# Sample rows of four token-major sections by plain products of the raw weights, and another order at the start of the kernel

## The chip, the cores and the metric

One NeuronCore of a Trainium2 chip runs the whole kernel. The metric is the device time of one execution in microseconds (us); lower is better. The engines are named as in the profile: PE (TensorE; PEld is its weight load), ACT (ScalarE), DVE (VectorE), POOL (GpSimd), and SP, which here only issues transfers.

## The reference, cut to what matters

Two layers of a streaming encoder are computed in float32 for two groups that share the weights: 512 prompt rows and 32 sample rows, each of 1024 values. The change touches the input projections of the two mixers, `h = xn @ w_in` with `xn = rmsnorm(x, norm_mix)`:

```python
def rmsnorm(x, g, eps=1e-6):
    xf = x.astype(F32)
    y = xf * lax.rsqrt(jnp.mean(xf * xf, axis=-1, keepdims=True) + eps) * g.astype(F32)
    return y.astype(x.dtype)
...
    h = jnp.einsum('btd,de->bte', xn, w_in)
    a_q, a_f, a_i, a_g, b_q, b_k, b_v, b_g, b_lr = split_cols(h, AB_SIZES)
...
    h = jnp.einsum('btd,de->bte', xn, w_in)
    c_q, c_k, c_v, c_f, d_q, d_k, d_v, d_iq, d_ik, d_iw = split_cols(h, CD_SIZES)
```

Four groups of columns of `h` are wanted with tokens on the partitions ("token-major"): `a_i` and `b_v` in layer 0 (512 columns each), `d_v, d_iq, d_ik, d_iw` together with `c_f` in layer 1 (460 columns), and there `c_v` (512 columns).

## The kernel before, in words

Tokens are kept as `xT[128, 8, 544]`: 8 tiles (k) of the model width on the partitions, 512 prompt and 32 sample tokens side by side. A float32 product is made of three passes of the format fp32r: an operand is split into hi and lo, and hi*hi, hi*lo and lo*hi are added up. Weights come in chunks of 128x1024 values (512 KB) through a ring of four slots (`SLOTS`): SP loads chunk c into `w_raw` (`load`), ACT writes `w_hi` (`hi(c)`), POOL writes `w_lo` (`lo(c)`), PE multiplies. `load(c)` waits until POOL has split chunk c-4 (`lo_done`). `hi(c)` waits for its landing and until PE is through with chunk c-4 (`chunk_done`). ACT calls `ahead(c)` in its own fixed program order, which makes the splits up to c+2 (`LEAD`). Every engine has one order, written out by hand, and a semaphore wait holds back all that stands behind it.

An ordinary chunk is a `job`: 48 products of 272 columns (L1176) into a pair of PSUM banks. Jobs take the two pairs (banks 0,1 and 2,3) in turn; `wait_pair(j)` holds PE until the reader of job j-2 has freed the pair (`frees`, `pair_free0` and `pair_free1`).

A token-major section is four chunks, of two k each, with the tokens as stationary operand and 512 (or 460) weight columns moving; the prompt tiles fill banks 4 to 7, a bank per 128 tokens. Its first chunk is called 0, C_BV, C_M1 and C_CV. After the last chunk come four tiles one by one, and ACT copies each out. The 32 sample rows are a fifth tile in a bank of the section's pair. In layer 0 they take three products per k (L1233, L1391, form 128*32). In layer 1 hi and lo of the rows are put side by side as 64 stationary columns (`pair_rows`), which makes two products per k (L1430); ACT copies the lower half out (`copy_rest`) and one product with `ident_r` adds it (`add_rest`, L1382).

Around the sections: `norm` makes the sums of squares on PE (L1275, L1279), `rms` makes the scales from them on ACT (L748 to L759). `low_rank` (L1224) makes 16 plain float32 products of 272 columns, four at a time on four groups of 32 array columns. Right behind section 0 stand the products of `("gk", 0)` (L1466), which is job 3, and wait for the pair that section 0, job 1, has used. Behind C_M1 stand the jobs of C_CK[0] and C_CK[1] (C_M1 + 4 and + 5), and behind the second one the turning of the indexer's keys (L1605), which waits for ACT's copies at L1114; between the section and those copies ACT makes the split of C_M1 + 6.

Of the kernel before, what the change touches and what calls it, by code (L numbers as in the profile page):

```python
# [59 lines left out]
def build(nc, I, O):  # L60
# [168 lines left out]
    with ExitStack() as ctx:  # L229
# [18 lines left out]
        rest_sb = oh[0:TS, 0, 0:512]  # L248
        rows2 = ol[:, KT - 1, 0:KT * 2 * TS].rearrange("p (k t) -> p k t", k=KT)
        ident_r = sb("ident_r", [TS, TS], F32R)  # L250
# [26 lines left out]
        rest_copied, rest_added, rows_paired = sem("rest_copied"), sem("rest_added"), sem("rows_paired")  # L277
# [91 lines left out]
        lrT = gate[:, 1, :]  # L369
        m0_only = sb("m0_only", [P, BH * BDK + P + T // 2])[:, :]  # L370
# [101 lines left out]
        SECTIONS = [C_M1, C_CV]  # L472
# [101 lines left out]
        def _(pool):  # L574
# [60 lines left out]
            for c in range(C_LR):  # L635
                halves_lo(c)
# [37 lines left out]
        def _(act):  # L674
# [15 lines left out]
            def first_x():  # L690
# [7 lines left out]

                def x_hi(k):
                    act.wait_ge(xc_dve, max(2, k + 1))  # L700
                    act.activation(oh[:, k, :], xT[:, k, :], ACT.Copy, scale=pc("mix0", k)).then_inc(raw_hi, 1)
# [7 lines left out]
                act.wait_ge(x_turned, 3)  # L709
                act.activation(xT[:, 1, 0:TP], ps[:, 1, :], ACT.Copy).then_inc(xc_act, 1)  # L710
                act.wait_ge(s_part, 2)
                act.wait_ge(xc_act, 1)
# [3 lines left out]
                for q in range(1, SLOTS):  # L716
                    hi(q)
                    x_hi(2 * q)
# [5 lines left out]

            def pair_rows(n):

                act.wait_ge(s_nl, KT * (n + 1))
                for x, at in ((xh, 0), (xl, TS)):
                    act.activation(rows2[:, :, at:at + TS], x[:, :, TP:T], ACT.Copy).then_inc(rows_paired, 1)
# [161 lines left out]
            def copy_rest(c0, N):  # L891

                act.activation(rest_sb[:, 0:N], ps[TS:2 * TS, 2 * (jof[c0] % 2), 0:N], ACT.Copy).then_inc(rest_copied, 1)

            def wait_rest(c0):
                act.wait_ge(rest_added, SECTIONS.index(c0) + 1)

# [7 lines left out]
            def take_rest(c0, N):  # L905
                act.wait_ge(tile_done, NT * TM.index(c0) + 1)
                copy_rest(c0, N)
# [7 lines left out]
            def take_sample_values(c0, v0):  # L915

                act.wait_ge(tile_done, NT * TM.index(c0) + 1)
                act.activation(val[0:TS, NT, v0:v0 + 512], ps[0:TS, 2 * (jof[c0] % 2), :], ACT.Copy, scale=rcol[0:TS, NT:NT + 1])\
                   .then_inc(frees(c0), 1)
# [13 lines left out]
            act.wait_ge(s_const, 3)  # L933
            act.activation(ident_r[:, :], ident[0:TS, 0:TS], ACT.Copy).then_inc(rest_copied, 1)
            ahead(C_BV + 3 - LEAD + 1)
            take_sample_values(C_BV, AH * ADV)
            take_values(C_BV, AH * ADV, rcol)
# [140 lines left out]
            pair_rows(2)  # L1078
# [4 lines left out]
            take_rest(C_M1, TBW)  # L1083
            for i in range(NT + 1):
                m, b = (P, 4 + i) if i < NT else (TS, 2 * (jof[C_M1] % 2))
                if i == NT:
                    wait_rest(C_M1)
# [772 lines left out]
        def _(dve):  # L1860
# [62 lines left out]
            def add_back(n, c0):  # L1923
# [25 lines left out]
                if n < 4:  # L1949
                    rest(KT - 1)  # L1950
# [506 lines left out]
```

## Time and profile before

| | us |
|---|---|
| median of 3 runs | 1413.3 |
| lowest, highest | 1408.51, 1417.63 |
| the profiled execution | 1411.63 |
| its span, first to last instruction | 1409.8 |
| PE busy in it | 1382.7 |
| ACT, DVE, POOL busy | 556.5, 581.5, 591.9 |

The span starts with the first instruction; start times below count from there. A matmul's busy time includes its way through the array, so consecutive ones overlap and their cost is the distance of their starts.

### The profile page before, as it was taken

What the parts mean: (1) busy time and instruction counts of PE and PEld (TensorE: products, weight loads), DVE (VectorE), ACT (ScalarE), POOL (GpSimd) and SP (SyncE); (2) the same over time, 40 slices, a digit from 0 to 9 for tenths busy, and PEclk for the clock granted to TensorE, in tenths of its full rate; (3) what the DMA queues carried; (4) which work ended last, traced back from release to release, by engine and by line L of the source; (5) the groups of instructions that cost most, each with busy time, mean ns of one, the idle gap of its engine ahead of it and who ended that gap; (6) DMA issues with size and microseconds to landing.
All of it is one profiled execution on the core that took longest, in us unless ns stands there. A gap on an engine that the chain in (4) does not pass through costs nothing.

```text
span 1409.8 us, 27237 instructions
## 1 busy us (share of the span) xinstructions
PE 1382.7 (98%) x11018; PEld 1306.4 (93%) x11022; DVE 581.5 (41%) x1074; ACT 556.5 (39%) x901; POOL 591.9 (42%) x309
## 2 busy tenths in 40 slices
PE   9999999999999999999999999999999999999997
PEld 7888889999999999999988778778999999999997
DVE  5545565463321332123416966654632112311334
ACT  5546657344422333122464344344543224321223
POOL 4332222336453344434444375564344434443442
PEclk9999999999999999999999999999999999999999
DMA  6321221333333233322333322111233322332221
GB/s 183 91 75 50 65 65 53 106 90 90 89 105 89 75 87 107 88 62 71 88 91 87 76 92 68 49 31 31 68 96 91 105 62 87 89 105 75 82 67 64
DMA packets 206118, 114.39 MB, mean 81 GB/s; under 512 B 16548, under 2 KB 200792, under 8 KB 206040
## 3 DMA queue, kind: packets, MB, share of 16 engines
q1 hardware_dynamic: 200640, 109.39, 27.2%
q10 hardware_dynamic: 5400, 3.89, 0.9%
q8 instruction: 58, 0.95, 0.3%
q14 instruction: 20, 0.16, 0.0%
HBM read 107.30 MB, written 5.96 MB: 80 GB/s over the span
## 4 chain that ended last, share of the span: by engine, by line
PE 90%; DVE 5%; ACT 2%; issue 2%; DMA 0%; ACTq 0%; DVEq 0%
PE ps L1176 66%; PE ps L1419 3%; PE ps L1339 3%; DVE arena L2099 2%; PE ps L1233 2%; PE ps L1391 2%; PE ps L1368 2%; PE ps L1354 2%; PE ps L1735 2%; PE ps L1691 1%; PE ps L1703 1%; PE ps L1481 1%; PE ps L1430 0%; ACT arena L878 0%; PE ps L1727 0%
## 5 line engine op out<-in xcount | busy, mean ns | idle before, releaser
L611 POOL TENSOR_TENSOR w_lo<-w_raw,w_hi 128x1024 fp32r<-128x1024 f32 x197 | 489.7, 2489 | 694.2 <-ACT w_hi L688 694.2
L1176 PE MATMUL ps<-x_hi,w_hi 128*128 128x272 f32 x1792 | 373.3, 289 | 2.4 <-DVE arena L2076 2.0
L1176 PE MATMUL ps<-x_hi,w_lo 128*128 128x272 f32 x1792 | 370.9, 288 | 0.0
L1176 PE MATMUL ps<-x_lo,w_hi 128*128 128x272 f32 x1792 | 369.4, 288 | 0.0
L1176 PEld LDWEIGHTS ps<-x_hi,w_hi 128*128 128x128 f32 x1792 | 281.5, 188 | 6.9 <-issue 6.0
L1176 PEld LDWEIGHTS ps<-x_lo,w_hi 128*128 128x128 f32 x1792 | 281.6, 189 | 0.0
L1176 PEld LDWEIGHTS ps<-x_hi,w_lo 128*128 128x128 f32 x1792 | 279.7, 189 | 0.0
L688 ACT ACTIVATE w_hi<-w_raw 128x1024 fp32r<-128x1024 f32 x201 | 210.3, 1050 | 156.9 <-PE ps L1176 138.6
L1176 PE MATMUL ps<-o_hi,w_hi 128*128 128x272 f32 x864 | 179.2, 289 | 0.2 <-DVE xT L1942 0.2
L1176 PE MATMUL ps<-o_hi,w_lo 128*128 128x272 f32 x864 | 178.8, 288 | 0.0
L1176 PE MATMUL ps<-o_lo,w_hi 128*128 128x272 f32 x864 | 178.2, 288 | 0.0
L1176 PEld LDWEIGHTS ps<-o_hi,w_hi 128*128 128x128 f32 x864 | 135.8, 188 | 0.8 <-issue 0.7
L1176 PEld LDWEIGHTS ps<-o_lo,w_hi 128*128 128x128 f32 x864 | 135.8, 188 | 0.0
L1176 PEld LDWEIGHTS ps<-o_hi,w_lo 128*128 128x128 f32 x864 | 134.9, 189 | 0.0
L785 ACT ACTIVATE o_hi<-arena 128x544 f32 x44 | 29.0, 659 | 197.2 <-DVE arena L1978 197.2
L1971 DVE TENSOR_TENSOR arena<-ps,rstd 128x544 f32<-128x544 f32 x44 | 31.9, 725 | 160.3 <-PE ps L1176 151.9
L781 ACT ACTIVATE arena<-arena 128x544 f32<-128x544 f32 x44 | 29.0, 660 | 169.4 <-DVE arena L1971 169.4
L1993 DVE TENSOR_TENSOR xT<-ps,xT 128x544 f32 x32 | 23.2, 725 | 163.0 <-PE ps L1176 163.0
L585 POOL TENSOR_SCALAR arena<-arena,small 128x384 f32<-128x384 f32 (+4 forms) x50 | 53.9, 1091 | 74.0 <-DVE small L2309 74.0
L1978 DVE TENSOR_TENSOR arena<-arena,ps 128x544 f32<-128x544 f32 x44 | 31.7, 721 | 126.2 <-PE ps L1176 126.0
L1981 DVE TENSOR_TENSOR o_lo<-arena,o_hi 128x544 f32 x44 | 31.9, 725 | 42.4 <-ACT o_hi L785 42.4
L1973 DVE TENSOR_TENSOR arena<-arena 128x544 f32<-128x544 f32 x44 | 33.8, 768 | 37.3 <-ACT arena L781 37.3
(325 smaller groups left out, 1748.7 us busy)
## 6 DMA issues: line engine op xcount, KB each, us to landing
w_raw<-in_ffn_w_in SPq DMA_DIRECT2D x88, 512.0 KB, 3.8
w_raw<-in_ffn_w_out SPq DMA_DIRECT2D x32, 512.0 KB, 3.8
w_raw<-in_ab_w_in SPq DMA_DIRECT2D x28, 512.0 KB, 3.8
w_raw<-in_cd_w_in SPq DMA_DIRECT2D x13, 512.0 KB, 3.7
w_raw<-in_ffn_w_out SPq DMA_DIRECT2D x16, 384.0 KB, 3.3
w_raw<-in_ab_w_out SPq DMA_DIRECT2D x8, 512.0 KB, 4.2
arena<-in_x_prompt SPq DMA_DIRECT2D x4, 512.0 KB, 7.4
w_raw<-in_cd_w_in SPq DMA_DIRECT2D x8, 256.0 KB, 3.7
```

What stands on the lines that cost most here:

```text
L585: ins = pool.tensor_scalar(p_, p_, rec[:, x % 4, j:j + 1], None, ALU.mult)
L611: pool.tensor_tensor(wl[:, s, :], raw[:, s, :], wh[:, s, :].bitcast(F32), ALU.subtract).then_inc(lo_done, 1)
L688: act.activation(wh[:, s, :], raw[:, s, :], ACT.Copy).then_inc(hi_done, 1)
L781: act.activation(fsig[:, k // 2, :], fg[:, k // 2, :], ACT.Sigmoid).then_inc(f_sig, 1)
L785: act.activation(oh[:, bass.ds(i * 2 + k // 2, 1), :], fh[:, k // 2:k // 2 + 1, :], ACT.Copy).then_inc(f_hi, 1)
L1176: mm = pe.matmul(ps[0:M, b + h, 0:HALF], w[:, s, k * M:(k + 1) * M], xs[x][:, k, h * HALF:(h + 1) * HALF], start=(begin and k == ks[0] and ...
L1339: mm = pe.matmul(ps[:, 7, 0:HALF], w[:, c % SLOTS, k * P:(k + 1) * P], (xh, xl)[x][:, k, h * HALF:(h + 1) * HALF], start=(k == 0 and a == ...
L1419: mm = pe.matmul(ps[:, 4 + i, 0:N], (xh, xl)[x][:, k, i * P:(i + 1) * P], w[:, s, kk * N:(kk + 1) * N], start=(k == 0 and a == 0), stop=(k ...
L1971: dve.tensor_tensor(two(fgk), pair(g), two(rstd[:, :]), ALU.mult).then_inc(frees(g), 1)
L1973: dve.tensor_tensor(fgk, fgk, fsig[:, k, :], ALU.mult).then_inc(f_mul, 1)
L1978: dve.tensor_tensor(two(fh[:, k, :]), two(fgk), pair(u), ALU.mult).then_inc(frees(u), 1)
L1981: dve.tensor_tensor(ol[:, hid, :], fh[:, k:k + 1, :], oh[:, hid, :].bitcast(F32), ALU.subtract)\
```

## The change

The sample rows of all four sections are now plain float32 products from `w_raw` itself, with `x * gamma` of the sample rows (`xs_m0`, `xs_m1`) as stationary operand. Four k run side by side on four groups of 32 array columns (`sample_parts`), once behind the section's second chunk and once ahead of the tiles of its last. ACT copies the 128 rows of partial sums out (`copy_parts`), and one plain product with `fold`, four identities of 32 below one another, adds them (`sample_sum`), behind the first tile. The sample result now stands in the second bank of the pair. A slot of `w_raw` that PE still has to read is not loaded again before PE is through with the section's second chunk (for the first two slots) or its last (for the other two): `PART_LOADS`. At the start of the kernel the first quarter of x is transposed ahead of the sample rows, odd k are copied out by ACT instead of DVE, and the first `norm` moves behind the third chunk and the second `sample_parts`.

```diff
-        SECTIONS = [C_M1, C_CV]
+        PART_LOADS = {c0 + q: c0 + (q | 1) for c0 in TM for q in range(4)}
+        gain = lambda name: par[:, prow[name]:prow[name] + KT].rearrange("p (k o) -> p k o", o=1).broadcast_to([P, KT, TS])
...
                 if c >= SLOTS or not isinstance(it, int):
                     sp.wait_ge(lo_done, c - SLOTS + 1 + 4 * it)
+                if isinstance(it, int) and c - SLOTS in PART_LOADS:
+                    sp.wait_ge(chunk_done, PART_LOADS[c - SLOTS] + 1)
...
-            for c in range(C_LR):
-                halves_lo(c)
+            halves_lo(0)
+            halves_lo(1)
+            pool.wait_ge(xc_dve, 2)
+            pool.wait_ge(s_part, 2)
+            pool.tensor_tensor(xs_m0, xT[:, :, TP:T], gain("mix0"), ALU.mult).then_inc(xs_gained, 1)
+            halves_lo(2)
+            halves_lo(3)
...
-            def take_values(c0, v0, rows):
+            def take_values(c0, v0):
 
                 for i in range(NT):
                     wait_tile(c0, i)
-                    act.activation(val[:, i, v0:v0 + 512], ps[:, 4 + i, :], ACT.Copy, scale=rows[:, i:i + 1]).then_inc(s_val, 1)
...
+                    act.activation(val[:, i, v0:v0 + 512], ps[:, 4 + i, :], ACT.Copy, scale=rcol[:, i:i + 1]).then_inc(s_val, 1)
+                    if i == 1:
+                        act.wait_ge(parts_added, TM.index(c0) + 1)
+                        act.activation(val[0:TS, NT, v0:v0 + 512], ps[0:TS, sample_bank(c0), :], ACT.Copy, scale=rcol[0:TS, NT:NT + 1])\
+                           .then_inc(frees(c0), 1)
 
             first_x()
+            copy_parts(0, parts_m0, 512)
             rms(0, 0)
-            take_sample_values(0, 0)
             ahead(C_LR)
-            take_values(0, 0, rcol)
+            take_values(0, 0)
...
-            pair_rows(2)
             hp[0] = C_M1 + LEAD
             for c in range(C_M1, C_M1 + 4):
                 ahead(c)
             rms(2, 2 * (jof["norm"] % 2))
-            take_rest(C_M1, TBW)
...
+            copy_parts(C_M1, parts_m1, TBW)
...
             keep_busy(6)
             pe.wait_ge(s_gam, 16)
             pe.transpose(ps[:, 2, 0:NG], gam_in, ident[0:NG, 0:NG]).then_inc(s_part, 1)
+            turn_in(0)
             pe.wait_ge(x_landed[NT], 16)
             for k in range(KT):
                 mm = pe.transpose(ps[:, 3, k * TS:(k + 1) * TS], xs_in[:, k * P:(k + 1) * P], ident[0:TS, 0:TS])
             mm.then_inc(x_turned, 1)
-            turn_in(0)
             keep_busy(2)
...
+            def sample_parts(c0, q, N):
+
+                xs = xs_m0 if c0 < C_M1 else xs_m1
+                for g in range(4):
+                    k = 2 * (q - 1) + g
+                    mm = pe.matmul(ps[BLK * g:BLK * (g + 1), 2 * (jof[c0] % 2), 0:N], xs[:, k, :],
+                                   raw[:, (c0 + k // 2) % SLOTS, (k % 2) * N:(k % 2 + 1) * N], start=(q == 1), stop=(q == KT // 2 - 1),
+                                   skip_group_check=True)
+                return mm
+
+            def sample_sum(c0, N):
+
+                n = TM.index(c0) + 1
+                pe.wait_ge(parts_copied, n)
+                pe.wait_ge(s_fold, 1)
+                pe.matmul(ps[0:TS, 2 * (jof[c0] % 2) + 1, 0:N], fold[:, :], (parts_m0 if c0 < C_M1 else parts_m1)[:, 0:N],
+                          start=True, stop=True).then_inc(parts_added, 1)
...
+                pe.wait_ge(hi_done, q + 1)
+                sample_parts(0, q, 512).then_inc(tile_done, 1)
+                pe.wait_ge(xc_dve, 5)
+                pe.wait_ge(xc_act, 4)
+                norm(0, 0)
                 pe.wait_ge(raw_lo, KT)
                 pe.wait_ge(lo_done, q + 1)
-                for i in [NT] + list(range(NT)):
+                for i in range(NT):
...
-                    if i == NT:
+                    if i == 0:
                         low_rank()
+                        sample_sum(0, 512)
                 mm.then_inc(chunk_done, 2)
...
-                    sample_rows(q).then_inc(chunk_done, 1)
+                            mm = tile(q, kk, i)
+                    if q == 1:
+                        wait_pair(jof[c0])
+                        pe.wait_ge(xs_gained, 2)
+                        mm = sample_parts(c0, q, N)
+                    mm.then_inc(chunk_done, 1)
```

On ACT, at the end of section 0, a row `w_hi<-w_raw` is a split (`raw_landed2` is the landing of chunk 6), L913 (now L919) copies a tile of values out, L918 (now L922) the sample rows. Before:

```order
L755 ACTIVATE rstd<-rstd 128x544 [waits act_s]
L759 ACTIVATE rcol<-rcol 128x4 [waits pair_free0]
L759 ACTIVATE rcol<-rcol 32x1
L918 ACTIVATE arena<-ps,rcol 32x512 [waits tile_done,rcol_done]
L688 ACTIVATE w_hi<-w_raw 128x1024 [waits chunk_done,raw_landed2]
L913 ACTIVATE arena<-ps,rcol 128x512 [waits tile_done] x3
L913 ACTIVATE arena<-ps,rcol 128x512 [waits chunk_done]
L688 ACTIVATE w_hi<-w_raw 128x1024 [waits chunk_done,raw_landed3]
L822 ACTIVATE arena<-arena 128x544 [waits pair_free1,unit_dve]
```

The same place now; the copy of the partial sums stands further up, ahead of `rms`:

```order
L764 ACTIVATE rstd<-rstd 128x544 [waits act_s]
L768 ACTIVATE rcol<-rcol 128x4 [waits pair_free0]
L768 ACTIVATE rcol<-rcol 32x1
L699 ACTIVATE w_hi<-w_raw 128x1024 [waits chunk_done,raw_landed2,rcol_done]
L919 ACTIVATE arena<-ps,rcol 128x512 [waits tile_done] x2
L922 ACTIVATE arena<-ps,rcol 32x512 [waits parts_added]
L919 ACTIVATE arena<-ps,rcol 128x512 [waits tile_done]
L919 ACTIVATE arena<-ps,rcol 128x512 [waits chunk_done]
L699 ACTIVATE w_hi<-w_raw 128x1024 [waits chunk_done,raw_landed3]
L831 ACTIVATE arena<-arena 128x544 [waits pair_free1,unit_dve]
```

The sample copy, which frees the pair, stood ahead of the split of chunk 6 and now stands behind it and two values. On PE the end of section 0 and what follows it reads now (L1475 is the product of `("gk", 0)`):

```order
L1249 MATMUL ps<-w_lo,o_hi 128x512
L1475 MATMUL ps<-arena,m0_only 128x272 [waits pair_free0,pair_free1,m0_in]
L1475 MATMUL ps<-arena,m0_only 128x272
L1177 MATMUL ps<-o_hi,w_hi 128x272 [waits pair_free0,lo_done]
L1177 MATMUL ps<-o_hi,w_hi 128x272
```

Its wait for both pairs is as it was; what comes ahead of the release on ACT has moved. On ACT in section C_M1 (`raw_landed1` and `raw_landed2` are the landings of C_M1 + 4 and C_M1 + 5), first before, then now:

```order
L688 ACTIVATE w_hi<-w_raw 128x1024 [waits chunk_done,raw_landed1]
L688 ACTIVATE w_hi<-w_raw 128x1024 [waits chunk_done,raw_landed2]
L748 ACT_TABLE_LOAD [waits s_const]
L748 ACTIVATE rstd<-ps,small 128x544 [waits ss_done]
L752 ACTIVATE rcol<-ps,small 128x4
L752 ACTIVATE rcol<-ps,small 32x1
L755 ACT_TABLE_LOAD
L755 ACTIVATE rstd<-rstd 128x544 [waits act_s]
L759 ACTIVATE rcol<-rcol 128x4 [waits pair_free0]
L759 ACTIVATE rcol<-rcol 32x1
L893 ACTIVATE o_hi<-ps 32x460 [waits tile_done,rcol_done]
```

```order
L699 ACTIVATE w_hi<-w_raw 128x1024 [waits chunk_done,raw_landed1]
L699 ACTIVATE w_hi<-w_raw 128x1024 [waits chunk_done,raw_landed2]
L757 ACT_TABLE_LOAD [waits s_const]
L757 ACTIVATE rstd<-ps,small 128x544 [waits ss_done]
L761 ACTIVATE rcol<-ps,small 128x4
L761 ACTIVATE rcol<-ps,small 32x1
L764 ACT_TABLE_LOAD
L764 ACTIVATE rstd<-rstd 128x544 [waits act_s]
L768 ACTIVATE rcol<-rcol 128x4 [waits pair_free0]
L768 ACTIVATE rcol<-rcol 32x1
L903 ACTIVATE parts_m1_51<-ps 128x460 [waits tile_done,rcol_done]
```

The order is the same, but L903 is what the product behind PE's first tile waits for, while L893 was wanted only behind the fourth. On SP the loads of C_M1 + 4 to C_M1 + 9 were one row that waited for `lo_done` alone; now:

```order
L524 DMA w_raw<-in_cd_w_in 128x2x452 [waits lo_done]
L524 DMA w_raw<-in_cd_w_in 128x2x8
L524 DMA w_raw<-in_cd_w_in 128x8x128 [waits chunk_done,lo_done] x4
L524 DMA w_raw<-in_cd_w_in 128x8x128 [waits lo_done] x2
L524 DMA w_raw<-in_cd_w_in 128x2x512 [waits lo_done] x4
```

Four loads behind each section now wait for PE.

## Rows read from the trace of the kernel before

**Rows 1.** The page: granted clock of PE in tenths, and the chain that ended last.
```profile
PEclk9999999999999999999999999999999999999999
PE 90%; DVE 5%; ACT 2%; issue 2%; DMA 0%; ACTq 0%; DVEq 0%
```

**Rows 2.** The longest waits of PE: us in total, times, longest.
```profile
PE ps L1354 <- DVE xT L2294: 4.0, 7, 1.5
```

**Rows 3.** Timeline of PE at the start: start us, us, instruction, count, idle before.
```profile
6.00 1.06 PE L1206 MATMUL ps<-ident,arena 32*128 32x32 f32 x8 [0.56 <-DMA arena<-in_x_sample]
7.00 1.97 PE L1198 MATMUL ps<-ident,arena 128*128 128x128 f32 x8
...
9.61 2.44 PE L1233 MATMUL ps<-w_hi,o_hi 128*128 128x512 f32 x5
11.88 1.04 PE L1198 MATMUL ps<-ident,arena 128*128 128x128 f32 x8
```

**Rows 4.** Loads of x, by line L536: durations, starts, time to landing.
```profile
L536 SPq DMA_DIRECT2D arena<-in_x_prompt x4: 455/468/475, 0.8 to 4.1; - x4
...
DMA to landing us min/median/max: 3.9/7.4/9.9
```

**Rows 5.** Timeline of PE at the end of section 0.
```profile
37.61 0.39 PE L1233 MATMUL ps<-w_lo,o_hi 128*32 128x512 f32 x1
37.93 2.04 PE L1224 MATMUL ps<-xT,w_raw 128*32 128x272 f32 x32
39.90 0.50 PE L1233 MATMUL ps<-w_hi,o_hi 128*128 128x512 f32 x1
40.24 0.40 PE L1233 MATMUL ps<-w_hi,o_lo 128*128 128x512 f32 x1
...
45.57 1.08 PE L1466 MATMUL ps<-arena,m_only 128*128 128x272 f32 x4
```

**Rows 6.** Timeline of ACT around the end of section 0.
```profile
40.30 1.04 ACT L688 ACTIVATE w_hi<-w_raw 128x1024 fp32r<-128x1024 f32 x1
...
45.77 0.69 ACT L913 ACTIVATE arena<-ps,rcol 128x512 f32<-128x512 f32 x1 [0.69 <-PE ps L1233]
46.36 1.05 ACT L688 ACTIVATE w_hi<-w_raw 128x1024 fp32r<-128x1024 f32 x1
```

**Rows 7.** Two loads issued back to back, by line L518 from 40 to 41 us.
```profile
L518 SPq DMA_DIRECT2D w_raw<-in_ab_w_in x2: 368/742/1117, 40.1 to 40.5; - x2
...
DMA to landing us min/median/max: 3.6/4.5/5.4
```

**Rows 8.** Timeline of PE in and behind section C_M1.
```profile
721.10 0.37 PE L1430 MATMUL ps<-w_hi,o_lo 128*64 128x460 f32 x1
...
721.94 0.36 PE L1419 MATMUL ps<-w_hi,x_hi 128*128 128x460 f32 x1
...
733.40 0.37 PE L1419 MATMUL ps<-w_lo,x_hi 128*128 128x460 f32 x1
...
734.02 0.39 PE L1176 MATMUL ps<-x_hi,w_hi 128*128 128x272 f32 x1
...
747.72 1.51 PE L1605 MATMUL ps<-ident,arena 128*64 128x128 f32 x10
```

**Rows 9.** Timeline of ACT in and behind section C_M1.
```profile
722.20 1.06 ACT L688 ACTIVATE w_hi<-w_raw 128x1024 fp32r<-128x1024 f32 x1 [6.83 <-PE ps L1430]
...
727.44 0.28 ACT L759 ACTIVATE rcol<-rcol 128x4 f32<-128x4 f32 x2
...
735.17 1.04 ACT L688 ACTIVATE w_hi<-w_raw 128x1024 fp32r<-128x1024 f32 x1
...
743.10 1.27 ACT L1114 ACTIVATE arena<-ps 128x256 f32<-128x256 f32 x4 [0.49 <-issue]
```

**Rows 10.** Timeline of ACT in section C_CV.
```profile
793.50 1.06 ACT L688 ACTIVATE w_hi<-w_raw 128x1024 fp32r<-128x1024 f32 x1 [5.37 <-PE ps L1430]
...
795.87 0.20 ACT L1128 ACTIVATE small<-small 128x1 f32<-128x1 f32 x1
```

More of the change, by code:

```diff
@@ L708, in first_x @@
                 hi(0)
-                act.wait_ge(x_turned, 3)
-                act.activation(xT[:, 1, 0:TP], ps[:, 1, :], ACT.Copy).then_inc(xc_act, 1)
+                x_copy(1)
                 act.wait_ge(s_part, 2)
-                act.wait_ge(xc_act, 1)
+                act.wait_ge(xc_dve, 2)
                 x_hi(1)
@@ L889, in head_hi, with copy_parts, sample_bank @@
                 act.activation(oh[:, unit(u)[2][e][3], :], osb, ACT.Copy).then_inc(o_hi, 1)
[L891 to L896, printed above, removed]
+            def copy_parts(c0, dst, N):
+                act.wait_ge(tile_done, NT * TM.index(c0) + 1)
+                act.activation(dst[:, 0:N], ps[:, 2 * (jof[c0] % 2), 0:N], ACT.Copy).then_inc(parts_copied, 1)
+            def sample_bank(c0):
+                return 2 * (jof[c0] % 2) + 1
             def wait_tile(c0, i):
@@ L932, in _ @@
             act.activation(cm[:, 4:12], cm[:, 4:12], ACT.Exp).then_inc(s_lb, 1)
-            act.wait_ge(s_const, 3)
-            act.activation(ident_r[:, :], ident[0:TS, 0:TS], ACT.Copy).then_inc(rest_copied, 1)
             ahead(C_BV + 3 - LEAD + 1)
-            take_sample_values(C_BV, AH * ADV)
-            take_values(C_BV, AH * ADV, rcol)
+            copy_parts(C_BV, parts_m0, 512)
+            take_values(C_BV, AH * ADV)
             for u in range(NU):
@@ L1082, in _ @@
             rms(2, 2 * (jof["norm"] % 2))
-            take_rest(C_M1, TBW)
-            for i in range(NT + 1):
-                m, b = (P, 4 + i) if i < NT else (TS, 2 * (jof[C_M1] % 2))
+            copy_parts(C_M1, parts_m1, TBW)
+            for i in [0, 1, NT, 2, 3]:
+                m, b = (P, 4 + i) if i < NT else (TS, sample_bank(C_M1))
                 if i == NT:
-                    wait_rest(C_M1)
+                    act.wait_ge(parts_added, TM.index(C_M1) + 1)
                 else:
@@ L1128, in _ @@
             act.activation(small[:, 111:112], eps_c, ACT.Exp)
-            take_rest(C_CV, CH * HD)
-            for i in range(NT + 1):
-                m, b = (P, 4 + i) if i < NT else (TS, 2 * (jof[C_CV] % 2))
+            copy_parts(C_CV, parts_m1, CH * HD)
+            for i in [0, 1, NT, 2, 3]:
+                m, b = (P, 4 + i) if i < NT else (TS, sample_bank(C_CV))
                 if i == NT:
-                    wait_rest(C_CV)
+                    act.wait_ge(parts_added, TM.index(C_CV) + 1)
                 else:
@@ L1398, in second_section @@
                         for i in range(NT):
-                            product(q, kk, i)
-                    if q == 0:
+                            mm = product(q, kk, i)
+                    if q == 1:
                         wait_pair(jof[C_BV])
-                    for kk in range(2):
-                        mm = product(q, kk, NT)
+                        mm = sample_parts(C_BV, q, 512)
                     mm.then_inc(chunk_done, 1)
@@ L1406, in second_section @@
                 pe.wait_ge(lo_done, C_BV + q + 1)
-                for i in [NT] + list(range(NT)):
+                sample_parts(C_BV, q, 512).then_inc(tile_done, 1)
+                for i in range(NT):
                     for kk in range(2):
@@ L1421, in tile @@
                     return mm
-                def sample_rows(q):
-                    s = (c0 + q) % SLOTS
-                    if q == 0:
-                        wait_pair(jof[c0])
-                        pe.wait_ge(rows_paired, 2)
-                    for kk in range(2):
-                        for w in (wh, wl):
-                            mm = pe.matmul(ps[0:2 * TS, 2 * (jof[c0] % 2), 0:N], rows2[:, 2 * q + kk, :], w[:, s, kk * N:(kk + 1) * N],
-                                           start=(q + kk == 0 and w is wh), stop=(2 * q + kk == KT - 1 and w is wl))
-                    return mm
                 for q in range(KT // 2 - 1):
```

94 lines of the change are left out of this document (43 added, 51 removed).

## The prediction

> **What bounds the kernel now.** I read the page first: PE makes 90% of the chain that ended last, and its granted clock is full in every slice [rows 1]. Its list of waits is short, and the longest single one is 1.5 us [rows 2]. So a product taken away is worth its distance to the next start, and anything new that PE waits for is paid in full. That sets two questions: how much PE work goes, and who can now keep PE waiting. For the first I read the timeline of PE at the places of the change; for the second the diff, the orders of ACT and SP, and the timeline of ACT at the same places. I sum against the profiled execution, 1411.63 us with a span of 1409.8; the median of the runs, 1413.3, is 1.7 us above it.
>
> **PE work removed and added.** A product of 512 columns costs 0.232 us (23 steps from 40.24 to 45.57 [rows 5]). One of 460 columns costs 0.21 (four from 721.10 to 721.94 [rows 8]). What a new group of four plain products costs is shown by `low_rank`: 16 plain products of 272 columns, four side by side, run from 37.93 to 39.90, which is 0.49 us for a group of four; the whole passage from 37.61 to 40.24 holds besides them two ordinary products, so that 2.63 - 0.46 - 1.97 = 0.20 is left for changing over [rows 5]. With 512 columns a group is then 0.49 x 512/272 + 0.20 = 1.12 us, with 460 columns 1.03. The product with `fold` is a single plain one and takes as long as a group. Each section makes two groups and one such product.
> - Section 0: 24 x 0.232 = 5.57 go, 3 x 1.12 = 3.36 come: -2.2. The same for C_BV: -2.2.
> - C_M1: 16 x 0.21 = 3.36 and `add_rest` with its changeover (733.61 to 734.02, 0.41 [rows 8]) go, 3 x 1.03 = 3.09 come: -0.7. C_CV: 16 x 0.232 + 0.41 = 4.12 go, 3.36 come: -0.8.
> The sum is -5.9. If the four products of a group ran one after the other, a group would take 4 x 0.92 and the eight groups 22 us more; `low_rank` does not do so.
>
> **The start.** The first quarter of x was issued at 0.8, and the shortest landing of the four took 3.9 us, which puts it at 4.7 [rows 4]; the sample rows let PE go on only at 6.00 [rows 3]. The transposes of x can now fill that idle stretch, so the first large product starts some 0.6 us earlier than 9.61, and one of the five that ran at 0.43 us (9.61 to 11.88 for five [rows 3]) goes, worth 0.2 more than counted. I take -0.8, between 0 and -0.8 if the clock rises no sooner, and down to -2.5 if it rises with the earlier work. The copies that move to ACT and the reduction for `fold` lie on engines that PE does not wait for there; they cost nothing unless ACT falls some 5 us behind. Together: -6.7.
>
> **Wait 1, behind section 0, the largest.** Before, the slot of chunk 6 was loaded as soon as POOL had split chunk 2, and the split of chunk 6 ran on ACT at 40.30, well ahead of the section's end [rows 6]. Now the load of chunk 6 waits until PE is through with the whole section. ACT meets the split of chunk 6 in `ahead(C_LR)`, behind `rms` and ahead of `take_values`, and stands there. Queued behind it are the copies of values and the sample copy, and it is the sample copy that frees the pair for which the products of `("gk", 0)` wait, right behind the section. So PE ends the section and then waits for: last product to issue 0.2, landing 3.7 (3.6 is the shorter one of a pair [rows 7]), split 1.04, two value copies at 0.59 apart (45.77 to 46.36), sample copy 0.69 [rows 6]. That is 6.8 us; with the landing between 3.6 and 4.5 it is 6.7 to 7.6. The other three loads queued behind this one on SP (chunks 7 to 9) come later too, but their work starts behind `("gk", 0)`, which moves with the wait: ACT is then as far behind PE as before. What is late next is the copy of the partial sums of C_BV: ACT's chain arrives there about 0.15 us behind PE. I add that.
>
> **Wait 2, inside C_M1.** C_M1 + 4 and C_M1 + 5 are now loaded when PE is through with C_M1 + 1, not earlier. ACT makes both splits, then `rms`, then the copy that the product with `fold` waits for behind the first tile. Counted from the end of C_M1 + 1: issue 0.2, second landing 0.4 + 5.4 (the longer one of the pair issued at 40.1 and 40.5 [rows 7]), from the split's start to the end of `rms` 5.5 (722.20 to 727.72 [rows 9]), copy 0.6: 12.1 us. PE is there after 24 x 0.21 + 1.03 + 6 x 0.21 = 7.3. The wait is 4.8 us, and 3.0 if the second load lands as soon after its issue as the first (0.4 + 3.6).
>
> **Wait 3, inside C_CV.** The same with less on ACT: 0.2 + 5.8, split to small activation 2.6 (793.50 to 796.07 [rows 10]), copy 0.7: 9.3, against PE's 5.57 + 1.12 + 1.39 = 8.1. That is 1.2, or nothing with the early landing. In C_BV ACT has no such chain between split and copy, so no wait of this kind.
>
> **The clock.** After the two waits PE has been idle for 6.8 and 4.8 us. The trace has no idle stretch of such length except at the start, and what follows there runs at 1.2 GHz: transposes 0.21 us apart against 0.11 later, products 0.43 against 0.23, from 6.00 until 11.88 [rows 3], though the clock row is full. After the idle stretch of 1.5 us [rows 2] products ran at full pace. The first wait is over four times as long as that, so I take it as the start's case: 5.9 us at half pace lose 2.9 us. For the second I take none. The bounds are 0 for both and 2.9 for both.
> The Trainium skill, TensorE: Matmul & The Clock Gate, Part 1, says that the idle array is throttled to half its clock and that only sustained work lifts this. By that rule the first wait costs more than its length; by the middle of this trace alone it would not, and the forecast would be 2.9 us lower.
>
> **Sum.** -6.7 + 6.8 + 0.15 + 4.8 + 1.2 = +6.2, and +2.9 for the clock: +9.1. The profiled execution would take 1420.7, and the median of runs about **1422 us**, 0.6% more than before. About 1% is what a measurement of this kernel can tell from no change, so this is most likely "within 1%".
>
> **Rivals.**
> - The clock stays up after wait 1: 1413.3 + 6.2 = 1419.5. For it: the granted clock never left full in the page. Against: nor did it at the start, where the paces were halved. 0.20.
> - It falls after wait 2 as well: 1422 + 2.9 = 1425. For it: 4.8 us is three times the longest idle stretch that ran on at full pace. 0.13.
> - A further wait behind C_M1. ACT's split of C_M1 + 6 stands ahead of the copies of L1114 and now waits for a load issued at the section's end: it moves from 1.15 (735.17 less 734.02) to 3.9 us behind it. The copies ended at 744.4 and would then end at 747.1, PE comes for them at 747.72 [rows 8, 9]. The slack is 0.6 us; a late landing gives a wait of 1 to 3 us: 1425. 0.08.
> - The other side: wait 1 does not reach PE, because ACT gets to the sample copy before it stands still. Then the sum is -6.7 + 0.15 + 4.8 + 1.2 = -0.6: 1413. It decides by one thing, whether the pair is freed ahead of the split of chunk 6. The order of ACT says that it is not. 0.07. If the loads land so early that waits 2 and 3 go too, 1407: 0.03.
> - The four products of a group are not side by side: +22, 1444. It would also be the case in which the change does not do what it says. Against it stands `low_rank`. 0.03.
> The forecast itself has 0.46.
>
> **Numbers.** Faster by over 1% would be under 1399, which no case but a lucky measurement gives: 0.02. Slower by over 1% would be over 1427.4: the last rival, and part of the three with further waits, 0.11. Within 1%: 0.87. The range goes from 1410 (the clock stays up and the start gains more, or the measured median is low, as single runs of before lie 1408.5 to 1417.6) to 1430 (both clocks and a late landing).
>
> **What the profile of the changed kernel would show.** Right: PE idle for 6 to 8 us ahead of the `("gk", 0)` products, released by ACT's sample copy, with ACT waiting just before for a landing of `w_raw`; PE idle for 3 to 5 us ahead of the `fold` product in C_M1, released by ACT's copy of the partial sums; products behind the first at half their pace; groups of four plain products taking about 1.1 us. Wrong: the sample copy ahead of the split on ACT's timeline, sample groups of over 2 us, or products behind the waits at the old pace. The prediction fails by size if landings of loads issued together take other times than the pair I used, since all three waits hang on them.

## The result, and the profile after

The changed kernel took 1422.75 us in the median of 4 runs (1421.57 to 1424.02), the kernel before 1412.28 us in the median of 4 beside them (1408.51 to 1417.63). The ratio is 1.0081, 95% interval 1.0064 to 1.0097: slower, by less than 1%. The profiled execution took 1421.65 us with a span of 1419.8, which is 10.0 us over both numbers of before.

Where a group of rows is named in brackets, the same view of the kernel before stands there. The page, granted clock of PE in tenths and the chain that ended last [rows 1]:
```profile
PEclk9999999999999999999999999999999999999999
PE 88%; DVE 6%; ACT 2%; issue 2%; DMA 1%; ACTq 0%; DVEq 0%; POOL 0%; SPq 0%; POOLq 0%
```
The page hardly shows the change: the clock row is full again. The list of PE's waits shows it [rows 2]: us in total, times, longest.
```profile
PE ps L1475 <- issue: 7.0, 1, 7.0
PE ps L1242 <- ACT parts_m L903: 4.9, 2, 4.4
PE ps L1548 <- DVE arena L2112: 4.2, 5, 1.2
```
Two lines are new and stand on top. Where they lie, the timeline of PE at the end of section 0 shows [rows 5]:
```profile
42.48 0.40 PE L1249 MATMUL ps<-w_lo,o_hi 128*128 128x512 f32 x1
49.91 2.15 PE L1475 MATMUL ps<-arena,m_only 128*128 128x272 f32 x4 [7.03 <-issue]
51.47 1.04 PE L1177 MATMUL ps<-o_hi,w_hi 128*128 128x272 f32 x2
```
"issue" means that the profile shows nothing that the product waited for in these 7.03 us. The timeline of ACT shows what it was [rows 6]:
```profile
47.04 1.06 ACT L699 ACTIVATE w_hi<-w_raw 128x1024 fp32r<-128x1024 f32 x1 [9.76 <-issue]
48.01 1.25 ACT L919 ACTIVATE arena<-ps,rcol 128x512 f32<-128x512 f32 x2
49.15 0.66 ACT L922 ACTIVATE arena<-ps,rcol 32x512 f32<-32x512 f32 x1
```
and the four loads issued from 42 to 45 us, duration, starts, time to landing [rows 7]:
```profile
L524 SPq DMA_DIRECT2D w_raw<-in_ab_w_in x4: 368/476/884, 43.0 to 44.5; - x4
...
DMA to landing us min/median/max: 4.0/5.3/6.5
```
PE ends the section at 42.7 (42.48 and one pitch of 0.23). Only then is chunk 6 loaded (43.0), it lands 4.0 later, ACT splits it from 47.04, makes two value copies, and the sample copy of L922 ends at 49.81, 0.1 us ahead of PE. The second wait, on PE and on ACT in C_M1 [rows 8, 9]:
```profile
731.46 0.98 PE L1232 MATMUL ps<-w_raw,xs_m 128*32 128x460 f32 x8
732.36 0.47 PE L1436 MATMUL ps<-w_hi,x_hi 128*128 128x460 f32 x1
...
738.29 1.74 PE L1242 MATMUL ps<-parts_m,fold 128*32 128x460 f32 x2 [4.41 <-ACT parts_m L903]
739.96 0.75 PE L1436 MATMUL ps<-w_hi,x_hi 128*128 128x460 f32 x1
740.51 0.59 PE L1436 MATMUL ps<-w_hi,x_lo 128*128 128x460 f32 x1
...
745.68 0.41 PE L1177 MATMUL ps<-x_hi,w_hi 128*128 128x272 f32 x2
```
```profile
730.27 1.06 ACT L699 ACTIVATE w_hi<-w_raw 128x1024 fp32r<-128x1024 f32 x1 [12.94 <-DMA w_raw<-in_cd_w_in]
732.13 1.06 ACT L699 ACTIVATE w_hi<-w_raw 128x1024 fp32r<-128x1024 f32 x1 [0.79 <-DMA w_raw<-in_cd_w_in]
733.20 1.28 ACT L757 ACT_TABLE_LOAD   x1
...
737.68 0.55 ACT L903 ACTIVATE parts_m<-ps 128x460 f32<-128x460 f32 x1
```
Two landings, two splits and `rms` stand ahead of the copy. Behind the wait the tile products follow each other at 0.38 us, not at 0.21 (from 740.51 to 743.96), and the product with `fold` takes 1.67. The groups of four last 0.90 us here (731.46 to 732.36). The third wait is short:
```profile
812.96 1.04 PE L1242 MATMUL ps<-parts_m,fold 128*32 128x512 f32 x2 [0.44 <-ACT parts_m L903]
```
Last, the granted clock by stretches, the column ahead of the last two (stretch, its length, then busy us of PE, PEld, DVE, ACT and POOL, clock, DMA share, GB/s):
```profile
50.00:55.00 5.00, 5.00 (x20) 4.53 (x21) 0.78 (x1) 3.79 (x6) 2.90 (x2) 0.54 0.37 116
55.00:60.00 5.00, 5.00 (x43) 5.00 (x42) 3.31 (x3) 3.68 (x4) 2.51 (x1) 1.00 0.01 2
...
740.00:750.00 10.00, 10.00 (x54) 9.32 (x54) 0.26 (x2) 3.23 (x9) 0.00 (x0) 0.80 0.32 84
```
With PE busy throughout, the granted clock is 0.54 of full speed in the 5 us behind the first wait, so 1.2 GHz nearly all the time, and 0.80 in the 10 us from 740. A slice of the page is 35 us wide and rounds this away. The same view of the kernel **before** holds such a stretch too:
```profile
905.00:910.00 5.00, 5.00 (x23) 3.56 (x23) 3.17 (x10) 1.99 (x6) 0.76 (x1) 0.66 0.39 105
```

**The ledger.** Where the changed kernel's products start, less where those of before start, read on both timelines of PE (us; the predicted column is that of the prediction's terms, summed by place):

| place | before | after | gained or lost there | predicted |
|---|---|---|---|---|
| end of section 0 | 45.57 | 42.70 | -2.87 | -3.0 |
| first product of `("gk", 0)` | 45.57 | 49.91 | +7.21 | +6.8 |
| C_BV starts | 58.52 | 65.11 | +2.25 | +2.9 |
| C_BV ends | 86.20 | 90.92 | -1.87 | -2.05 |
| C_M1 starts | 708.21 | 713.17 | +0.24 | 0 |
| C_M1 ends | 734.02 | 745.68 | +6.70 | +4.1 |
| C_CV starts | 780.35 | 791.91 | -0.10 | 0 |
| C_CV ends | 806.60 | 818.21 | +0.05 | +0.4 |
| PE behind 915 | 915.34 | 925.44 | -1.51 | 0 |
| end of span | 1409.8 | 1419.8 | -0.1 | 0 |

The sum is +10.0 against a predicted +9.15 (given as +9.1). The -1.51 is no gain: it is the stretch of before at 905 to 910 with a clock of 0.66, which the profile of after doesn't have.

### The profile page after: what moved, and what is told of

Same layout as the page of the kernel before. It is cut to its first block, busy times and chain, and to the rows that moved or that the text cites. A ratio compares the mean times of both kernels' runs of the same rounds, so it can differ in the third digit from the quotient of the medians.

```text
span 1419.8 us, 27244 instructions
## 1 busy us (share of the span) xinstructions
PE 1380.4 (97%) x11012; PEld 1298.6 (91%) x11012; DVE 584.8 (41%) x1074; ACT 557.4 (39%) x903; POOL 594.8 (42%) x310
## 4 chain that ended last, share of the span: by engine, by line
PE 88%; DVE 6%; ACT 2%; issue 2%; DMA 1%; ACTq 0%; DVEq 0%; POOL 0%; SPq 0%; POOLq 0%
PE ps L1177 66%; PE ps L1361 3%; PE ps L1436 2%; DVE arena L2112 2%; PE ps L1390 2%; PE ps L1406 2%; PE ps L1744 2%; PE ps L1376 1%; PE ps L1700 1%; PE ps L1249 1%; PE ps L1712 1%; DMA w_raw<-in_cd_w_in 1%; PE ps L1490 1%; DVE o_lo L1887 0%; PE ps L1232 0%
```

## The experiments

My theory after the result: the PE work is saved as priced, and the loss is the two waits, each followed by a stretch at 1.2 GHz. The rivals: the order of copies and not the loads makes the wait; the clock falls for some other reason; a gain of PE work is given back anyway. Four kernels test the waits, by removing either and both, and by moving a copy; a fifth puts the late loads alone into the kernel before. All are edits of the kernel after, unless said otherwise, and each is compared with the kernel before on the same chip. Gains are given by these ratios; by the medians alone e1 gains 9.2 us and e3 is 5.9 us faster than the kernel before.

### e1: the third and fourth load of a section released by the sample group

```diff
                 if isinstance(it, int) and c - SLOTS in PART_LOADS:
-                    sp.wait_ge(chunk_done, PART_LOADS[c - SLOTS] + 1)
+                    last_c = PART_LOADS[c - SLOTS]
+                    if last_c - 3 in TM:
+                        sp.wait_ge(tile_done, NT * TM.index(last_c - 3) + 1)
+                    else:
+                        sp.wait_ge(chunk_done, last_c + 1)
```


> One edit of the kernel after: the loads that reuse the third and fourth slot of a section with a part of the sample product wait until the last group of four plain products of that section is done, not until the section's last chunk is done. In the changed kernel the first of these loads was issued at 42.96 us, with the end of section 0, and landed at 46.97; the groups of section 0 end near 32 us. My theory: wait 1 (7.0 us of PE ahead of the query-key product) is the landing of these loads plus the split and the copies behind it, so with loads issued some 10 us earlier the wait disappears or shrinks to under 1 us, and with it the slower clock behind it (another 2.3 us); waits 2 (4.4 us) and 3 (0.4 us) stay. That gives 1422.75 - 7.0 - 2.3 = 1413.5 us, with 1412 to 1416 allowed for a small rest of the wait. Rival A, the wait is the order of the copies on ACT (fold copy, split, values) and not the loads: no more than 1 us is won, 1421 to 1423. Rival B, the clock behind the wait falls for another reason than the wait: 1415.7, with half pace still to be seen after the section.

Measured: 1413.51 us (11 runs), ratio to before 1.0026 (1.0016 to 1.0037). The wait is gone. The timeline of PE, and ACT ahead of it:
```profile
42.88 0.40 PE L1253 MATMUL ps<-w_lo,o_hi 128*128 128x512 f32 x1
43.12 1.08 PE L1479 MATMUL ps<-arena,m_only 128*128 128x272 f32 x4
```
```profile
37.72 1.06 ACT L703 ACTIVATE w_hi<-w_raw 128x1024 fp32r<-128x1024 f32 x1
...
41.12 0.67 ACT L926 ACTIVATE arena<-ps,rcol 32x512 f32<-32x512 f32 x1
```
The first of these loads is issued at 32.6 instead of 43.0, its split runs at 37.72, and the sample copy is done at 41.8, ahead of the section's end. The order on ACT is unchanged, so rival A falls. From 40 to 60 us the clock is 1.00, and C_M1 shows the wait of 4.4 us as before. The edit is worth 0.55% (1.0081 to 1.0026), about 8 us, with 9.3 expected; the spans of the two profiled executions differ by 8.8.

### e2: the copy of the partial sums earlier in ACT's queue

```diff
-            for c in range(C_M1, C_M1 + 4):
+            for c in range(C_M1, C_M1 + 2):
                 ahead(c)
             rms(2, 2 * (jof["norm"] % 2))
+            ahead(C_M1 + 2)
             copy_parts(C_M1, parts_m1, TBW)
+            ahead(C_M1 + 3)
...
-            for c in range(C_CV, C_CV + 4):
+            for c in range(C_CV, C_CV + 3):
...
             copy_parts(C_CV, parts_m1, CH * HD)
+            ahead(C_CV + 3)
```


> One edit of the kernel after, on ACT's queue alone: in C_M1 the copy of the sample parts is placed ahead of the fourth split made in advance, with the third behind the second norm, and in C_CV ahead of the fourth as well. My theory: wait 2 (4.4 us of PE ahead of the fold product in C_M1) and wait 3 (0.4 us) are ACT's, which finishes splits queued ahead of the copy; with the order turned both go, and with wait 2 the slower clock behind it (about 2.5 us): 1422.75 - 4.4 - 0.4 - 2.5 = 1415.5 us. Wait 1 stays at 7.0 us. Rival: the splits that now come later are themselves what PE waits for next, so the wait moves to the first tile of the next section: 1420 to 1423. Between them, 1418, if the wait goes and the clock's share doesn't.

Measured: 1415.26 us (10 runs), ratio 1.0028 (1.0017 to 1.0040). Waits 2 and 3 are gone, wait 1 is still 7.0 us. PE in C_M1:
```profile
734.22 0.36 PE L1439 MATMUL ps<-w_lo,x_hi 128*128 128x460 f32 x1
734.51 0.96 PE L1245 MATMUL ps<-parts_m,fold 128*32 128x460 f32 x2
735.40 0.47 PE L1439 MATMUL ps<-w_hi,x_hi 128*128 128x460 f32 x1
```
The fold product takes 0.89 instead of 1.67, and the clock of 740 to 750 is 1.00. What is late next is nothing that PE waits for. The edit won 0.53%, 7.5 us, with 7.3 expected.

### e3: both edits

> The edits of the two kernels before this one together: the loads of the third and fourth slot released by the sample groups, and the copy of the sample parts earlier on ACT. My theory is additive: 1413.5 + 1415.5 - 1422.75 = 1406.3 us, which is 6 us under the kernel before (1412.3), the 5.9 us of PE work and 0.8 us of start that the change was priced to save without its waits. Rival: the gain of PE work is given back later (a stage that waits for DMA or for another engine takes it up): no faster than the kernel before, 1411 to 1413.

Measured: 1405.76 us (10 runs), ratio 0.9966 (0.9955 to 0.9976): faster than the kernel before by 4.8 us by the ratio and 5.9 by the medians, and the fastest kernel of this study. The two edits add up. The list of PE's waits begins with an old one:
```profile
PE ps L1555 <- DVE arena L2119: 4.1, 5, 1.2
```
Its timeline also gives the price of the work without any wait in it. Less before, the end of section 0 stands at -2.43, the end of C_BV at -4.33 (so C_BV gives 1.90), C_M1 takes 25.37 instead of 25.81 and C_CV 25.81 instead of 26.25 (0.44 each).

### e4: only the sample copy ahead of the split

```diff
             copy_parts(0, parts_m0, 512)
...
+            act.wait_ge(parts_added, 1)
+            act.activation(val[0:TS, NT, 0:512], ps[0:TS, sample_bank(0), :], ACT.Copy, scale=rcol[0:TS, NT:NT + 1])\
+               .then_inc(frees(0), 1)
```
(placed ahead of the split of chunk 6, with the same copy left out of `take_values` for section 0)

> One edit of the kernel after: in section 0 ACT's copy of the sample's values stands ahead of the first split of the query-key section, so that the pair of banks comes free before the loaded weights are split; the tile values stay behind the split. Loads are released as in the kernel after. The PE wait of 7.0 us in the kernel after ended with this copy. Main theory: the landing of the released loads (46.97 us) is the root, so the direct wait of the query-key product shrinks to nearly nothing (0 to 1 us, since it only needs the pair), but the split of the sixth chunk still ends near 50 us, and the section behind waits for it or for its low half: the sum of PE's waits up to C_BV falls by less than half of 7.0, and the time by 0 to 4 us, 1419 to 1423. Rival: PE needs nothing of that split for long enough, and the wait goes outright with its slower clock: 1413.5 us.

Measured: 1421.11 us (4 runs), ratio 1.0075 (1.0058 to 1.0092), no more than 0.6 per mille from the kernel after. The wait at the query-key product is gone and comes back 35 us later, ahead of C_BV's fold product:
```profile
42.36 0.40 PE L1252 MATMUL ps<-w_lo,o_hi 128*128 128x512 f32 x1
42.59 1.08 PE L1478 MATMUL ps<-arena,m_only 128*128 128x272 f32 x4
...
77.44 0.40 PE L1409 MATMUL ps<-w_lo,o_hi 128*128 128x512 f32 x1
81.88 1.92 PE L1245 MATMUL ps<-arena,fold 128*32 128x512 f32 x2 [4.04 <-ACT arena L903]
```
PE runs ahead of ACT by what it no longer waits, and ACT, held up by the same landing (its split still starts at 46.63), is met late at the next thing that PE needs of it. Between the two places ACT is not busy all the time, it waits for DVE and DVE for it: from ACT's L831 to the copy L903 this chain takes 30.4 us (50.82 to 81.25). It starts 3.2 us later than in the kernel before (47.64), while PE is 3.0 us earlier. The fold product, 1.84 us long, shows the half pace again. At the start of C_BV this kernel is 8.8 us ahead of the kernel after, at its end 1.1. So the root of wait 1 is the release of the loads, and the copy was only the place where it showed.

### e6: the waits of the loads alone, in the kernel before

```diff
+        PART_LOADS = {c0 + q: c0 + (q | 1) for c0 in TM for q in range(4)}
...
+                if isinstance(it, int) and c - SLOTS in PART_LOADS:
+                    sp.wait_ge(chunk_done, PART_LOADS[c - SLOTS] + 1)
```


> The kernel before (its sample rows computed as before, from halves) with one thing of the change alone: a load that reuses the third or fourth slot of a token-major section waits until the section's last chunk is done, the first and second until its second chunk is done. What this edit computes is unchanged. Theory one (mine): the late release costs PE time only where ACT is made to hold the pair of banks behind the loaded weights' split; here ACT copies the sample values of section 0 ahead of that split, so the query-key product starts with the end of section 0 (45.6 us), and what stays is an ACT chain some 6 us late, seen as waits of 1 to 3 us in all for low halves in C_BV: 1413 to 1416 us. Theory two: the late release costs its full wait whatever the order on ACT, 6.8 us plus 2.3 us of clock: 1421.

Measured: 1413.35 us (11 runs), ratio 1.0018 (1.0009 to 1.0027), against 1411.75 of before. PE's waits from 40 to 90 us are small:
```profile
PE ps L1394 <- DVE arena L2056: 0.8, 1, 0.8
PE ps L1179 <- POOL w_lo L614: 0.5, 1, 0.5
```
Theory one holds. The late release by itself costs 1.6 us by the medians and 2.5 by the ratio. Its price of 7 us comes with what the changed kernel makes PE need of ACT behind the split of what is loaded late: the sample copy in section 0 and, once that is out of the way, the copy of the partial sums in C_BV (e4).

### e5, e7, e8, e9: is the clock's fall caused by the idle time?

Here PE gets idle products (the identity with itself, read by nothing) to do while it waits; the waits stay as long. In e5 34 of them stand ahead of the query-key product of the kernel after:
```diff
+            wait_freed(pe, C_LR)
+            for _ in range(34):
+                pe.matmul(ps[:, 0, 0:P], ident[:, :], ident[:, :], start=True, stop=True)
```


> The kernel after with 34 idle products added (128x128 plain products of the identity with itself into a free bank, that nothing reads), between section 0 and the query-key product, where PE waited 7.0 us. They take no wait away: the product behind them still needs ACT's copy. In the kernel after the granted clock was 0.89 in 40 to 50, 0.54 in 50 to 55 us, and the 96 job products and 4 products behind the wait took 15.2 us instead of 12.95 before. My theory: the slower clock is caused by PE having nothing to do, so with PE kept busy the granted clock stays at 1.00 through 40 to 60 us, section C_BV begins 2.2 to 2.5 us earlier, and the time is 1422.75 - 2.3 = 1420.4 us; wait 2 and its clock stay. Rival: the longer time behind the wait is not the clock but the jobs waiting for the late loads (their low halves), and then nothing changes, 1422.8, or the idle products overrun the wait and it gets slower.

In e7 it is 22 of them, in the kernel e1, ahead of the fold product of C_M1:
```diff
                     if i == 0:
+                        if c0 == C_M1:
+                            for _ in range(22):
+                                pe.matmul(ps[:, 2 * (jof[c0] % 2) + 1, 0:P], ident[:, :], ident[:, :], start=True, stop=True)
                         sample_sum(c0, N)
```


> The kernel e1 (1413.51 us, wait 1 gone, wait 2 of 4.4 us left) with 22 idle products added (128x128 plain products of the identity into the bank that the fold product fills anew behind them), in C_M1 between the first tile and the fold product, where PE waits. The wait's length stays. My theory: the clock behind wait 2 costs 2.2 to 2.5 us (18 tile products took 5.72 us instead of 3.79, and the fold product 1.67 instead of 0.96), and is caused by the idle time: with PE busy the time is 1413.5 - 2.5 = 1411.0 us, 1410.5 to 1411.5. Rival: a wait of 4.4 us alone does not lower the clock, it lags from elsewhere: 1413.5.

Measured: e5 1422.82 us (4 runs, 1420.67 to 1425.98), where 1420.4 was expected; e7 1413.46 (12 runs), where 1411.0 was expected and e1 had 1413.51. By the medians both are misses, with nothing won, as the rivals had it (1422.8 and 1413.5). The traces say otherwise for the place itself. In e5 the query-key product starts at 50.30, 0.4 later than in the kernel after, yet C_BV starts at 63.25, 1.86 earlier, and the clock is full; but another stretch has half the clock:
```profile
50.00:60.00 10.00, 10.00 (x80) 9.84 (x79) 4.76 (x4) 7.20 (x9) 5.84 (x3) 1.00 0.19 57
150.00:160.00 10.00, 9.94 (x73) 8.45 (x65) 4.58 (x12) 7.10 (x20) 2.38 (x1) 0.50 0.01 3
```
From 153 to 163 us this execution loses 4.5 us against that of the kernel after. In e7, whose profiled execution was among its fastest (1410.93; the lowest is 1410.86), the end of C_M1 comes 2.8 us earlier than in e1, and the fold product behind the idle products takes 0.88:
```profile
724.19 5.07 PE L1471 MATMUL ps<-ident 128*128 128x128 f32 x44
729.20 0.96 PE L1246 MATMUL ps<-parts_m,fold 128*32 128x460 f32 x2
730.08 0.48 PE L1440 MATMUL ps<-w_hi,x_hi 128*128 128x460 f32 x1
```
The twelve times of e7 fall apart: five from 1410.9 to 1411.6, one of 1412.6, six from 1414.3 to 1418.7. e8 has idle products at both places, and e9 is the kernel after without an edit, for the comparison on one chip.

> The kernel after with idle products at both places: 31 instead of 34 between section 0 and the query-key product (34 overran the wait by 0.4 us), and 22 in C_M1 ahead of the fold product; they compute nothing that is read. In the two kernels that had one of them, the trace showed full clock where the half pace had been (C_BV 1.86 us earlier, and the end of C_M1 2.77 us earlier), but the medians did not move, because a half-rate stretch stood elsewhere (granted clock 0.50 in 150 to 160 us in the one) or in several of the timed executions (the twelve times of the other fall into 1410.9 to 1411.6 and 1414.3 to 1418.7). Theory one: these other stretches come by chance in any kernel, the cost of the idle time is real; then the lowest times of this kernel lie at 1422.75 - 2.2 - 2.5 = 1418 us, those of the kernel after near 1421.6, and the median at 1418 to 1420.5. Theory two: idle products buy nothing, the half-rate time is only moved to a later place: median 1422 to 1423 like the kernel after.

> The kernel after without any edit, to be compared with the one before it on the same chip and to see how its times scatter: 1421.5 to 1424.1 in four executions so far. Theory one (half-rate stretches elsewhere come by chance in any kernel): about 1422.7, with some executions 2 to 5 us above the rest, and a median 2 to 4.5 us above the kernel with idle products. Theory two: within 1 us of that kernel.

Measured: e8 1419.24 us (6 runs: 1416.74, 1417.43, 1417.91, 1420.57, 1422.63, 1424.39), e9 1421.67 (6 runs: four from 1421.19 to 1421.98, two of 1424.9). The lowest times differ by 4.45 us, with 3.6 to 4.7 expected; the medians differ by 2.4, with 2 to 4.5 expected, and the intervals of the two ratios still touch (1.0041 to 1.0072 and 1.0068 to 1.0097). In the profiled execution of e8, its slowest, the clock is full behind both waits and low elsewhere:
```profile
50.00:60.00 10.00, 10.00 (x79) 9.88 (x79) 5.47 (x5) 7.09 (x8) 5.92 (x3) 1.00 0.19 56
...
150.00:160.00 10.00, 9.94 (x77) 8.48 (x70) 3.96 (x8) 7.07 (x20) 2.37 (x1) 0.56 0.06 16
...
910.00:920.00 10.00, 9.01 (x48) 6.40 (x47) 4.67 (x15) 3.21 (x8) 4.77 (x3) 0.82 0.21 54
```
That of e9 has 1.00 in both of these late stretches. What follows: the half pace right behind each wait is caused by PE standing idle, which was shown at both places, and twice at each (clock 0.54 to 1.00 behind wait 1 in e5 and e8, the fold product 1.67 to 0.88 and 0.89 behind wait 2 in e7 and e8). On the times theory one fits the lowest ones and the median of e8, which lies in its range. What stays open is the rest of the scatter, and with it theory two in part. The stretches at 150 to 160 and 910 to 930 stood at the same two places in both profiled executions with idle products behind section 0, and at neither place in the other nine profiles; of these only that of before had a low stretch away from the two waits, at 905. The mean granted clock of every execution is on record and goes with the scatter: 0.998 and 0.999 in the three of e8 below 1418 us, 0.993 to 0.996 in its others. It does so without idle products too (e1: 0.993 in its two of 1418.3 us and above, 0.996 in the rest). But more than 4 us above the lowest time of their kernel lie 8 of the 22 executions with idle products and 2 of the 21 of after, e9 and e1. So low stretches come without idle products, and whether idle products make them more frequent is not settled; the counts and the two places point that way. For the comparison of e1, e2 and e3 it doesn't matter: their gains fit the sum without it.

## Why the prediction was right

The forecast was 1422.0 us, the measured median 1422.75, "within 1%" was the case with 0.87. The waits, which are the main part, came for the reason given. Four terms were off by more than half a microsecond. Two of them offset a part of the other two, and a slow stretch that only the profile of before had offset another part.

- **Wait 1** (6.8 predicted, 7.0 by the list of waits, 7.2 by the distance of the starts in the ledger): the chain was landing, split, two value copies, sample copy, as the timeline of ACT shows. The landing was 4.0, where 3.7 had been taken from a pair of loads [rows 7]. e1 and e4 show that the landing is the root. The rival by which the pair is freed ahead of the split (1413) was wrong in its condition, as the order on ACT says; but e4, which makes the condition true, gives 1421.1 and not 1413. Its price was wrong too: I had let the wait vanish and not asked where ACT, still late, is met next.
- **Wait 2** (4.8 predicted, 4.4): 12.0 us from the end of C_M1 + 1 (726.25) to the fold product, as against 12.1. e2 shows that it is ACT's order that makes it.
- **Wait 3** (1.2 predicted, 0.44), within its bounds of 0 to 1.2.
- **The clock behind wait 1** (2.9 predicted, 2.25 in the ledger): right in kind, and 0.65 too much in size, since the half pace lasted 4.7 us here (49.91 to 54.58) and not the 5.9 us of the start [rows 3]. That the start is the same case isn't shown: its paces are halved, but the profile's granted clock is 1.00 there. The Trainium skill, TensorE: Matmul & The Clock Gate, Part 1, has it that an idle array is the throttled state and that activity lifts it. The traces agree behind the wait: granted clock 0.54 behind 7.0 us of idle time, 1.00 with idle products in it. They don't agree at 905 to 910 us of the kernel before, where the clock was 0.66 with PE busy all the time.
- **The clock behind wait 2**: this is the step that failed. I took nothing for it and gave no reason. The trace shows 0.78 for the fold product and 1.87 for the 18 tile products behind it (5.72 instead of 3.85 in e3), 2.65 us together. e4 has the same behind a wait of 4.04 us: its fold product and the 18 tile products behind it take 7.95 us, and 5.28 in the kernel after, so 2.67 more. This was the rival with 0.13 at 1425. Its mechanism came true, while its number did not.
- **PE work** (-5.9 predicted): -1.87 in C_BV and -0.44 in each of C_M1 and C_CV, where -2.2, -0.7 and -0.8 were counted. A group by itself takes 0.90 for 460 columns and 0.99 for 512, where the scaling from `low_rank` gave 0.83 and 0.92 ahead of the 0.20 for changing over. So the scaling was too favourable. The changing over is much as counted: the ordinary product in front of a group and the one behind it each take 0.1 longer (732.36 to 732.68 is 0.32 instead of 0.21). With all of it, C_BV's three cost 5.57 - 1.87 = 3.70, or 1.23 each (1.12 predicted), and those of C_M1 (3.77 - 0.44)/3 = 1.11 (1.03 predicted). The sum with section 0 at the price of C_BV is -4.6, 1.3 less than predicted.
- **The start** (-0.8 predicted): section 0 with the start gave -2.87 in the profile of after, -2.43 in e3. Less 1.9 for the groups that is -1.0 and -0.5. The two executions differ in two ways. In that of after the pace was full at the first large products (four in 1.04 us from 8.50), in that of e3 it was half until about 11 us, as before (four in 1.85 us from 9.22). And in that of after PE then waited for a copy that the change had moved to ACT, which the prediction had called free:

```profile
18.98 0.66 PE L1197 MATMUL ps<-ident,arena 128*128 128x128 f32 x4 [0.80 <-ACT xT L712]
```
By this PE lost about 1.3 us of its lead: 1.76 us ahead of e3 at 13.60, 0.43 ahead at 19.39.
- **Elsewhere**: no wait came up in C_BV, and none at L1114's copies behind C_M1, where 0.6 us of slack had been counted.
- **A reading**: the list of waits of before holds a longer one than 1.5 us, 2.3 us ahead of PE's first product. It changes no term.

So the terms that were too favourable (work 1.3, the clock behind wait 2 2.65, wait 1 0.4 by the ledger) stand against those too unfavourable (wait 3 0.8, the clock behind wait 1 0.65, wait 2 0.4), and against the 1.5 us of slow stretch that only the profile of before had. That the total came so close, 1422.0 to 1422.75, is luck in good part; that waits 1 and 2 came, and their length, is not.

The change as such is good for PE: without the waits it saves 5 to 6 us (e3). It lost because a release was tied to the last use of a raw slot's section, though the sample group that reads the slot is done 10 us earlier, and because a copy that PE waits for stood behind splits that nothing needs yet.

## What to carry to other kernels

When a change makes PE read a buffer longer, follow the load that waits for it, then the in-order engine that handles the load, and price everything queued behind it: here 4 us of landing became 7 us of wait and 2.3 us of slow clock. Tie the release to the last reader, not to a counter that happens to come later, and put copies that PE waits for ahead of work made in advance. Removing the wait where it shows is worth little (e4: 1 to 2 us) while the engine behind it stays late; removing its root gave 8 us.

## What the runs showed of the hardware

- Idle stretches of PE of 7.0 us, 4.4 us and 4.0 us (e4) were each followed by a stretch at 1.2 GHz. It cost 2.25 us behind the first, 2.65 behind the second and 2.67 behind the third, so not less behind the shorter waits. Behind the waits of 1.5 us and below in the profile of the kernel after, the granted clock was 1.00 in every window of 5 us.
- The clock is also low at times where no long wait stands ahead (0.66 at 905 to 910 in before, 0.50 at 150 to 160 in e5, 0.56 in e8), worth 1.5 us in before and 4.5 in e5. It isn't visible in a row of tenths over slices of 35 us; only windows of 5 or 10 us show it. At the start of the kernel even these show 1.00, while five products of 512 columns took 2.27 us [rows 3], which take 1.14 later (31.04 to 32.18).
- Changing between products on the whole array and products on four column tiles costs about 0.1 us on either side (0.31 and 0.32 instead of 0.21), in the pitch of the ordinary products beside the group.
- Four loads of 512 KB issued within 1.6 us took 4.0, 4.9, 5.6 and 6.5 us to land; the first not much longer than the first of a pair (3.6).
